# Routing stage of a one-core decoder kernel: residual summed in halves, slot list by word transfers, first expert's weights and gather moved ahead

## The chip, the cores and the metric

One core of one Trainium2 chip. A time is the device time of one execution in microseconds (us); lower is better. A kernel is timed several times, and the median counts. Engines: TensorE (PE; its weight loads PEld), VectorE (DVE), ScalarE (ACT), GpSimd (POOL) and SyncE (SP), which here only issues transfers.

## What is computed

One layer of a decoder over 2048 tokens of width 1024, all in fp32: a mixer (mLSTM and gated linear attention), then a mixture of experts, then a last norm. The part that matters:

```python
h = h + parallel_mixer(rmsnorm(h, norm_mix), ...)         # ends with y @ w_out
h = h + hier_moe(rmsnorm(h, norm_ffn), ...)
# hier_moe: a group (best of 4), then two experts in it (best of 8), 32 experts in all
order = jnp.argsort(eid)                                  # 4096 (token, expert) pairs, sorted by expert
tok_buf = ... .at[pos].set(st)                            # the token of each slot; experts padded to whole blocks
gate, up = jnp.split(xb @ w_gu[e], 2, axis=-1)            # per block of slots
yb = (silu(gate) * up) @ w_down[e]
```

## The kernel before

The program runs in stages with a barrier between them: projection, recurrence, `project_out_and_route` (routing, some 876 to 1150 us), `experts` (1151 to about 2020 us) and `combine`. Every fp32 product is made of three (`mm3`): each operand is split into a high part (ScalarE copies it to fp32r) and a low part (VectorE subtracts), and hi.hi, hi.lo and lo.hi are summed in PSUM.

**Routing.** 16 tiles of 128 tokens. Per tile t TensorE turns y (L1453, 8 transposes, two tiles ahead), multiplies it with `w_out` (L1456: two halves of 512 columns, 24 products each, into `ps_o`), turns the new residual h (L1474), makes the router's logits (L1481, between the fifth and the sixth group of the next tile's first half), the rank of each token within its expert (L1486, L1487) and the slot table (L1492, L1493). VectorE adds the residual in one operation (L1608: `ps_o` + `x_in`, 128x1024; sets `h1_ready`, for which the turn of h and the next tile's projection wait), makes the sum of squares (L1610), places the tile before (`place`, L1666), makes the low part of y (L1585), the normed row (L1617) and the route (L1630).

**The slot table.** `place` knows for each (token, expert) pair its slot: a block and a lane. The table `slots` [128 lanes, 512 blocks] is summed in PSUM (`ps_c`) from products of one-hot matrices: `hots` makes them for the first choice on VectorE and for the second on GpSimd (L1390, L1391), and `table` (L1489) multiplies them, two products of 512 columns per tile. Unused slots stay 0. After the last tile VectorE counts the blocks (L1712 to L1729) and copies the table to `R["slots"]` (L1731). GpSimd also zeroes two blocks of `ys` in memory per tile (L1409).

**Loads.** SyncE loads y and x of the next tiles in a loop (L1432) and behind it all 12 slices of expert 0's weights (L1443). ScalarE stores h and the normed rows; its table set has Ln and Exp.

**Experts.** An expert is 12 slices (8 of `w_gu`, 4 of `w_down`) in `w_stage`, split in 13 pieces (`PIECES`: 5 of the gate columns, 4 of the up columns, 4 of `w_down`); ScalarE makes the high parts (L1930), VectorE the low parts (L1995). SyncE loads the next expert's slice as soon as a slice's pieces are split (L1817). GpSimd gathers the 128 rows of a block by the slot table (L1841), TensorE turns them (L1867), ScalarE and VectorE split them (L1922, L1989). In the first expert VectorE makes five low pieces, then the low part of x, then the others, then the block's own work, and behind it `rows_and_weights` (L2024, L2044): positions and weights for the last stage. An expert has one block or several; 45 blocks ran here.

Of the kernel before, what the change touches and what calls it, by code (L numbers as in the profile page):

```python
# [17 lines left out]
F32 = mybir.dt.float32  # L18
# [6 lines left out]
P = 128  # L25
# [1269 lines left out]
def project_out_and_route(nc, sem, K, x, norm_ffn, w_group, b_group, w_expert, b_expert, w_gu, w_down,  # L1295
                          w_stage, S, R):
# [4 lines left out]
    NBC = NE * (T // P)  # L1301
    with ExitStack() as ctx:
# [6 lines left out]
        w_hi = sb("wo_hi", [P, KC, D], F32R)  # L1309
        w_lo = sb("wo_lo", [P, KC, D], F32R)  # L1310
# [33 lines left out]
        tok1 = sb("tok1_f", [P, 1])  # L1344
# [33 lines left out]
        both_ready, ranked, picked, placed = sem("rt_both"), sem("rt_ranked"), sem("rt_picked"), sem("rt_placed")  # L1378
        hot0_ready, hot1_ready, tabled = sem("rt_hot0"), sem("rt_hot1"), sem("rt_tabled")
# [14 lines left out]
        with nc.Block() as block:  # L1394
            @block.gpsimd
            def _(pool):
# [8 lines left out]
                with pool.Fori(0, NT) as tile:  # L1405
                    row = pool.snap((tile * 2 + NE) * P)
# [12 lines left out]
            def _(sp):  # L1419
                for u in range(2):  # L1420
                    sp.dma_start(y_in[u][:, :], S["y"][u]).then_inc(y_sem[u], 16)
                for u in range(2):
                    sp.dma_start(x_in[u][:, :], x_v[u]).then_inc(x_sem[u], 16)
                with nc.allow_non_contiguous_dma("small router weights"):
# [7 lines left out]
                def step(t, u):  # L1432
                    tile = sp.snap(t)
                    sp.wait_ge(y_turned, t - 1)
                    sp.dma_start(y_in[u][:, :], S["y"][bass.ds(tile, 1)].rearrange("o p d -> (o p) d")).then_inc(y_sem[u], 16)
                    sp.wait_ge(h1_ready, t - 1)
                    sp.dma_start(x_in[u][:, :], x_v[bass.ds(tile, 1)].rearrange("o p d -> (o p) d")).then_inc(x_sem[u], 16)

                with sp.Fori(1, NT // 2) as i:
                    for u in range(2):  # L1440
                        step(2 * i + u, u)
                sp.wait_ge(w_split, KC)
                for i in range(KC + DE // P):  # L1443
                    load_expert_slice(sp, w_gu, w_down, slice(0, 1), i, w_stage).then_inc(w_next, 16)
# [3 lines left out]
            def _(pe):  # L1448
# [7 lines left out]
                def project(t, u, n, k_from=0, k_to=KC):  # L1456

                    if n == 0 and k_from == 0:
                        pe.wait_ge(lo_ready, t + 1)
                        pe.wait_ge(h1_ready, t)  # L1460
# [6 lines left out]
                    if n == 1:  # L1467
                        last.then_inc(out_done, 1)
# [20 lines left out]
                def table(t, first=False, last=False):  # L1489
                    pe.wait_ge(hot0_ready, t + 1)  # L1490
                    pe.wait_ge(hot1_ready, t + 1)
# [8 lines left out]
                def step(t, u, i, has_next):  # L1500
# [4 lines left out]
                    if not fixed or t >= 2:  # L1505
                        table(t - 2, fixed and t == 2)
# [18 lines left out]
                table(NT - 3)  # L1525
                logits(NT - 1)
                table(NT - 2)
# [3 lines left out]
                table(NT - 1, False, True)  # L1531

            @block.scalar
            def _(act):
# [36 lines left out]
                step(NT - 1, 1, False)  # L1571
                act.wait_ge(d_ready, 2 * NT)
# [7 lines left out]
            def _(dve):  # L1580
# [21 lines left out]
                def residual(t, u, i):  # L1602

                    dve.wait_ge(x_sem[u], 16 * i + 16)
                    dve.wait_ge(out_done, t + 1)
# [60 lines left out]
                def place(t):  # L1666
# [16 lines left out]
                    if not (isinstance(t, int) and t == 0):  # L1683
                        dve.wait_ge(hot1_ready, t)
                        dve.wait_ge(tabled, t)
# [4 lines left out]
                                             op0=ALU.mult, op1=ALU.add).then_inc(placed, 1)  # L1690
                    dve.drain()
                    hots(dve, 0, tok).then_inc(hot0_ready, 1)

                def step(t, u, i, first, has_next):
                    residual(t, u, i)
# [5 lines left out]
                    route(t, u)  # L1701

                step(0, 0, 0, True, True)
# [30 lines left out]
def experts(nc, sem, K, w_gu, w_down, w_stage, S, R, norm_final, h1, h1_in, nf):  # L1734
# [17 lines left out]
    with ExitStack() as ctx:  # L1752
# [6 lines left out]
        w_hi = sb("we_hi", [P, NPC, D], F32R)  # L1759
        w_lo = sb("we_lo", [P, NPC, D], F32R)  # L1760
        none = sb("idx_zero", [P, 1], I32)
        tok = sb("idx_tok", [P, 1], I32)
        xg = sb("xg", [P, D])
# [21 lines left out]
        ahead, xg_sem = sem("ex_ahead"), sem("ex_xg")  # L1785
# [3 lines left out]
        down_done, y_ready, y_out = sem("ex_down"), sem("ex_y"), sem("ex_y_out")  # L1789

# [19 lines left out]
        with nc.Block() as block:  # L1810
# [19 lines left out]
            def _(pool):  # L1830
# [4 lines left out]
                def gather(col, b):  # L1835

                    if not isinstance(b, int):
                        pool.wait_ge(x_turned, b)
# [5 lines left out]
                def expert(e):  # L1844
                    first, n = counts(pool, e)
                    if isinstance(e, int):
                        gather(slice(0, 1), 0)
                    else:
# [357 lines left out]
```

## Time and profile before

| | us |
|---|---|
| median of 3 runs | 2090.71 (2090.43 to 2094.93) |
| the profiled execution | 2097.58 |
| its span, first to last instruction | 2096.0 |

| engine | busy us | share of the span |
|---|---|---|
| PE | 1907.0 | 91% |
| PEld | 1611.7 | 77% |
| DVE | 1282.8 | 61% |
| ACT | 1018.3 | 49% |
| POOL | 231.3 | 11% |

The busy time of TensorE is modelled from pipelined products, so a row's duration is longer than the distance between the starts of two rows; distances are what a step costs. In a row of the timeline the bracket at its end tells how long the engine sat idle before it and what released it ("issue": nothing that the profile shows).

### The profile page before, as it was taken

How to read it: one execution, taken by the hardware profiler on the slowest of the kernel's cores; microseconds unless marked ns; L12 is line 12 of the kernel's file. 1: busy time of each engine (PE TensorE's matmuls, PEld its weight loads, DVE VectorE, ACT ScalarE, POOL GpSimd, SP SyncE). 2: the span in 40 equal slices, each digit the busy share in tenths (PEclk: the TensorE clock that was granted, in tenths of full speed). 3: DMA queues.
4: the chain of work that ended last, by engine and by line, in shares of the span. 5: the costliest groups of instructions: out<-in, count | busy, mean ns of one | idle time of the engine just before them, and what ended most of it. 6: DMA issues, size and time to landing. Idle time of an engine off the chain costs nothing. (4 is left out here: it accounts for less than half of the span.)

```text
span 2096.0 us, 33817 instructions
## 1 busy us (share of the span) xinstructions
PE 1907.0 (91%) x10406; PEld 1611.7 (77%) x10407; DVE 1282.8 (61%) x2488; ACT 1018.3 (49%) x1919; POOL 231.3 (11%) x256
## 2 busy tenths in 40 slices
PE   7999999998999799699996799999999999999940
PEld 6888888766888699588885678788888888888830
DVE  4410223477786488756766778666456865684658
ACT  4521334466543477511111577565455765574544
POOL 0000000000000111112323101001101110110034
PEclk9999999999999799899998899999999999999975
DMA  5332212143432599845656699857747995796699
GB/s 171 127 96 70 81 48 71 61 122 103 116 86 61 176 350 359 307 164 190 215 196 251 235 347 361 339 205 287 278 181 267 358 375 187 294 363 231 230 374 374
DMA packets 199232, 456.15 MB, mean 218 GB/s; under 512 B 29744, under 2 KB 87680, under 8 KB 199168
## 3 DMA queue, kind: packets, MB, share of 16 engines
q1 hardware_dynamic: 172240, 357.30, 48.4%
q0 software_dynamic: 15840, 57.68, 7.5%
q10 hardware_dynamic: 11088, 40.38, 4.8%
q8 instruction: 33, 0.54, 0.1%
q14 instruction: 31, 0.25, 0.0%
HBM read 341.31 MB, written 113.98 MB: 217 GB/s over the span
## 5 line engine op out<-in xcount | busy, mean ns | idle before, releaser
L1995 DVE TENSOR_TENSOR we_lo<-w_stage,we_hi 128x1024 fp32r<-128x1024 f32 (+1 forms) x416 | 450.7, 1135 | 53.9 <-ACT we_hi L1930 49.3
L1930 ACT ACTIVATE we_hi<-w_stage 128x1024 fp32r<-128x1024 f32 (+1 forms) x416 | 378.0, 992 | 54.6 <-DMA w_stage<-in_w_gu_dram 54.6
L68 PE MATMUL pe_u<-we_hi,xe_hi 128*128 128x256 f32 x720 | 203.3, 282 | 3.5 <-DVE we_lo L1995 3.5
L69 PE MATMUL pe_u<-we_lo,xe_hi 128*128 128x256 f32 x720 | 199.8, 278 | 0.0
L70 PE MATMUL pe_u<-we_hi,xe_lo 128*128 128x256 f32 x720 | 199.8, 277 | 0.0
L2015 DVE TENSOR_TENSOR hh<-sg,pe_u 128x256 f32<-128x256 f32 x90 | 37.9, 421 | 215.5 <-PE pe_u L70 162.5
L68 PE MATMUL pp<-xT_hi,wp_hi 128*128 128x512 f32 (+1 forms) x416 | 164.7, 396 | 5.3 <-DVE wp_lo L704 4.3
L69 PE MATMUL pp<-xT_lo,wp_hi 128*128 128x512 f32 (+1 forms) x416 | 163.4, 393 | 0.0
L70 PE MATMUL pp<-xT_hi,wp_lo 128*128 128x512 f32 (+1 forms) x416 | 163.1, 392 | 0.0
L68 PE MATMUL pe_g<-we_hi,xe_hi 128*128 128x512 f32 x360 | 144.8, 402 | 16.3 <-DVE we_lo L1995 13.4
L68 PE MATMUL pe_y<-we_hi,hT_hi 128*128 128x512 f32 x360 | 145.7, 405 | 0.0
L68 PEld LDWEIGHTS pe_u<-we_hi,xe_hi 128*128 128x128 f32 x720 | 135.5, 188 | 12.2 <-DVE we_lo L1995 10.5
L69 PE MATMUL pe_g<-we_lo,xe_hi 128*128 128x512 f32 x360 | 143.5, 399 | 0.0
L70 PE MATMUL pe_g<-we_hi,xe_lo 128*128 128x512 f32 x360 | 143.3, 398 | 0.0
L70 PE MATMUL pe_y<-we_hi,hT_lo 128*128 128x512 f32 x360 | 142.2, 395 | 0.0
L69 PE MATMUL pe_y<-we_lo,hT_hi 128*128 128x512 f32 x360 | 142.2, 395 | 0.0
L69 PEld LDWEIGHTS pe_u<-we_lo,xe_hi 128*128 128x128 f32 x720 | 135.9, 189 | 1.7
L70 PEld LDWEIGHTS pe_u<-we_hi,xe_lo 128*128 128x128 f32 x720 | 135.5, 188 | 0.0
L68 PE MATMUL pp<-wp_hi,xT_hi 128*128 128x512 f32 x320 | 127.1, 397 | 2.5 <-DVE xT_lo L718 2.5
L69 PE MATMUL pp<-wp_lo,xT_hi 128*128 128x512 f32 x320 | 125.5, 392 | 0.0
L70 PE MATMUL pp<-wp_hi,xT_lo 128*128 128x512 f32 x320 | 125.3, 392 | 0.0
L1839 POOL TENSOR_TENSOR idx_tok<-slots,idx_zero 128x1 int32<-128x1 int32 x46 | 33.8, 734 | 710.8 <-PE pe_x L1867 709.2
(308 smaller groups left out, 4080.6 us busy)
## 6 DMA issues: line engine op xcount, KB each, us to landing
w_stage<-in_w_gu_dram SPq DMA_DIRECT2D x256, 512.0 KB, 7.4
w_stage<-in_w_down_dram SPq DMA_DIRECT2D x128, 512.0 KB, 11.8
s_ys<-ysb ACTq DMA_DIRECT2D x45, 512.0 KB
s_ys<-zero_y POOLq DMA_DIRECT2D x32, 512.0 KB, 5.3
wp_stage<-in_w_in_dram SPq DMA_DIRECT2D x56, 256.0 KB, 3.6
r_kr<-s_kR SPq DMA_DIRECT2D x16, 640.0 KB, 7.1
r_val<-s_val SPq DMA_DIRECT2D x16, 514.0 KB, 7.8
p_early<-in_x_dram SPq DMA_DIRECT2D x16, 512.0 KB, 3.7
```

The lines of the kernel that those rows point to most:

```text
L68: pe.matmul(out, ah, bh, start=first, stop=False)
L69: pe.matmul(out, ah, bl, start=False, stop=False)
L70: return pe.matmul(out, al, bh, start=False, stop=last)
L1839: pool.tensor_tensor(tok[:, :], R["slots"][:, col], none[:, :], ALU.add)
L1930: act.activation(w_hi[:, k, c], w_stage[:, k, c], ACT.Copy).then_inc(w_hid, 1)
L1995: dve.tensor_tensor(w_lo[:, k, c], w_stage[:, k, c], w_hi[:, k, c].bitcast(F32), ALU.subtract).then_inc(w_split, 1)
L2015: dve.tensor_tensor(hh[:, c], sg[:, c], ps_u[a], ALU.mult).then_inc(h_ready, 1)
```

## The change

- The residual sum of a tile is made of two operations of 512 columns. The first (`residual_half`) waits for the first half of the projection (`first_half`) and stands on VectorE behind the route of the tile before; the second waits for `out_done`, as the whole sum did. TensorE's next projection waits for each half by itself.
- The one-hot products are left for the last two tiles (`NTAIL = 2`), both pairs on VectorE. For the other 14 tiles `place` computes each pair's index into a list in memory (`S["slots"]`, 65536 words, zeroed at the start by one transfer), and GpSimd writes 128 token numbers per choice there with an indirect transfer of single words. SyncE reads the list back when all are in, and the last operation of the stage adds it to the table.
- `w_hi` and `w_lo` of the routing stage and of the experts become one buffer; when the last projection is done ScalarE copies the high parts of expert 0's `w_gu` slices there, still in the routing stage. The slices are loaded one per tile from tile 4 on. In the experts' stage a tiny operation releases those nine pieces.
- GpSimd issues the gather of block 0 at the end of the routing stage.
- `rows_and_weights` runs before the low part of expert 0's first `w_down` piece.
- GpSimd's and SyncE's loops over tiles are written out.

```diff
@@ project_out_and_route: GpSimd
-                with pool.Fori(0, NT) as tile:
+                for tile in range(NT):
...
-                    pool.wait_ge(placed, tile + 1)
-                    pool.tensor_tensor(tok1[:, :], tok[:, :], zero[:, 0:1], ALU.add)
-                    pool.drain()
-                    hots(pool, 1, tok1).then_inc(hot1_ready, 1)
+                    if tile < NT - NTAIL:
+                        if tile == 0:
+                            pool.wait_ge(tab_cleared, 16)
+                        pool.wait_ge(indexed, tile + 1)
+                        for c in range(2):
+                            pool.indirect_dma_start(S["slots"], bass.IndirectOffsetOnAxis(ap=idx[:, tile, c:c + 1], axis=0),
+                                                    tokf[:, tile:tile + 1], None).then_inc(scattered, 16)
                 pool.wait_ge(zeroed, 32 * NT)
+                for u in range(2):
+                    pool.wait_ge(xt_out[u], 8 * NT)
+                pool.wait_ge(slots_ready, 1)
+                pool.indirect_dma_start(xg[:, :], None, S["xt"], bass.IndirectOffsetOnAxis(ap=R["slots"][:, 0:1], axis=0)
+                                        ).then_inc(xg_sem, 16)
@@ SyncE: the list cleared behind the x loads of tiles 0 and 1; then, for t in range(2, NT)
+                sp.wait_ge(zero_made, 1)
+                sp.dma_start(S["slots"].rearrange("(p q d) o -> p q (d o)", p=P, q=2),
+                             zero[:, :].rearrange("p (o d) -> p o d", o=1).to_broadcast((P, 2, D // 4))).then_inc(tab_cleared, 16)
...
-                for i in range(KC + DE // P):
-                    load_expert_slice(sp, w_gu, w_down, slice(0, 1), i, w_stage).then_inc(w_next, 16)
+                    if i >= 0:
+                        load_expert_slice(sp, w_gu, w_down, slice(0, 1), i, w_stage).then_inc(w_next, 16)
+                sp.wait_ge(scattered, 32 * (NT - NTAIL))
+                sp.dma_start(tab[:, :], S["slots"].rearrange("(p c) o -> p (c o)", p=P)).then_inc(tab_in, 16)
@@ TensorE
                     if n == 0 and k_from == 0:
                         pe.wait_ge(lo_ready, t + 1)
+                        pe.wait_ge(h_half, t)
+                    if n == 1:
                         pe.wait_ge(h1_ready, t)
...
-                    if not fixed or t >= 2:
-                        table(t - 2, fixed and t == 2)
...
                 logits(NT - 1)
-                table(NT - 2)
+                table(0, True, False)
@@ ScalarE
                 step(NT - 1, 1, False)
+                act.wait_ge(out_done, NT)
+                act.wait_ge(w_next, 16 * (KC + DE // P))
+                for k in range(KC):
+                    act.activation(w_hi[:, k, :], w_stage[:, k, :], ACT.Copy).then_inc(w_hid, 1)
                 act.wait_ge(d_ready, 2 * NT)
@@ VectorE
-                    dve.tensor_tensor(h1[u][:, :], ps_o[:, :], x_in[u][:, :], ALU.add).then_inc(h1_ready, 1)
+                    c = slice(0, D // 2)
+                    dve.tensor_tensor(h1[u][:, c], ps_o[:, c], x_in[u][:, c], ALU.add).then_inc(h_half, 1)
+
+                def residual(t, u):
+                    dve.wait_ge(out_done, t + 1)
+                    c = slice(D // 2, D)
+                    dve.tensor_tensor(h1[u][:, c], ps_o[:, c], x_in[u][:, c], ALU.add).then_inc(h1_ready, 1)
...
+                    if not (isinstance(t, int) and t >= NT - NTAIL):
+                        dve.tensor_scalar(li[:, :], qi[:, :], P - 1, 9, ALU.bitwise_and, ALU.logical_shift_left)
+                        dve.drain()
+                        dve.tensor_tensor(li[:, :], li[:, :], bi[:, :], ALU.add)
+                        dve.drain()
+                        dve.tensor_copy(idx[:, tile, :].rearrange("p o c -> p (o c)"), li[:, :]).then_inc(indexed, 1)
+                        return
...
                     normed(t, u, i)
                     route(t, u)
+                    if not (isinstance(t, int) and t == NT - 1):
+                        residual_half(t + 1, 1 - u, i + u)
...
-                dve.wait_ge(tabled, NT)
-                dve.tensor_copy(R["slots"][:, :], ps_c[:, :])
+                dve.wait_ge(tab_in, 16)
+                dve.wait_ge(tabled, NTAIL)
+                dve.tensor_tensor(R["slots"][:, :], ps_c[:, :], tab[:, :], ALU.add).then_inc(slots_ready, 1)
@@ experts: ScalarE
-                    for i in range(DP):
-                        w_high(e, i)
-                        if isinstance(e, int) and i == UP - 1:
-                            x_high(0)
+                    if isinstance(e, int):
+                        act.activation(started[:, 0:1], K["one"][:, :], ACT.Copy).then_inc(w_hid, DP)
+                        x_high(0)
+                    else:
+                        for i in range(DP):
+                            w_high(e, i)
@@ experts: VectorE
                     for i in range(UP, DP + 1):
+                        if isinstance(e, int) and i == DP:
+                            rows_and_weights()
                         w_low(e, i)
```

## Rows read from the trace of the kernel before

**Rows 1.** Stretches (us): busy PE, PEld, DVE, ACT, POOL; granted clock; DMA share; GB/s.
```profile
980.00:1000.00 20.00, 20.00 (x114) 17.15 (x113) 14.79 (x50) 2.56 (x6) 8.43 (x10) 1.00 0.63 221
...
1180.00:1200.00 20.00, 17.37 (x103) 14.68 (x102) 18.10 (x26) 13.13 (x17) 1.66 (x2) 1.00 0.61 190
...
1340.00:1360.00 20.00, 20.00 (x127) 17.65 (x125) 8.19 (x12) 6.56 (x10) 2.38 (x2) 1.00 0.93 355
```
**Rows 2.** Timeline, seam of tiles 13 and 14: start us, duration us, engine, line, operation.
```profile
1098.90 1.22 DVE L1608 TENSOR_TENSOR h<-pr_o,xr_in 128x1024 f32<-128x1024 f32 x1 [2.31 <-PE pr_o L70]
...
1099.49 0.48 PE L1492 MATMUL pr_c<-blk_hot,lane_hot 128*128 128x512 f32 x1
...
1100.04 0.18 PE L1486 MATMUL pr_l<-both,below_r 128*128 128x32 f32 x1
...
1100.27 1.07 PE L1474 MATMUL pr_x<-ident,h 128*128 128x128 f32 x8
```
**Rows 3.** All residual sums (source view), and the timeline of tile 1.
```profile
L1608 DVE TENSOR_TENSOR h<-pr_o,xr_in x16: 1223/1224/1225, 898.3 to 1129.9; 128x1024 f32<-128x1024 f32 x16
...
913.84 1.22 DVE L1608 TENSOR_TENSOR h<-pr_o,xr_in 128x1024 f32<-128x1024 f32 x1 [2.70 <-PE pr_o L70]
...
915.21 1.06 PE L1474 MATMUL pr_x<-ident,h 128*128 128x128 f32 x8 [0.47 <-DVE h L1608]
...
929.31 1.22 DVE L1608 TENSOR_TENSOR h<-pr_o,xr_in 128x1024 f32<-128x1024 f32 x1 [2.28 <-PE pr_o L70]
```
**Rows 4.** Timeline of VectorE in tile 1: a hot pair, and two halves from PSUM.
```profile
918.15 0.29 DVE L1390 TENSOR_SCALAR lane_hot<-iota,lane_f 128x128 fp32r<-128x128 f32 x1
...
918.81 1.28 DVE L1585 TENSOR_TENSOR yT_lo<-pr_y,yT_hi 128x512 fp32r<-128x512 f32 x2
```
**Rows 5.** Timeline: GpSimd issues zero stores, VectorE beside it.
```profile
952.51 1.49 POOL L1409 DMA_DIRECT2D s_ys<-zero_y  x2
...
953.46 0.54 DVE L1639 TENSOR_SCALAR gd<-lgt,gm 128x4 f32 x1 [0.53 <-issue]
```
**Rows 6.** Timeline, end of the routing stage.
```profile
1141.46 0.26 ACT L1573 ACTIVATE gex<-gd 128x64 f32<-128x64 f32 x1 [7.41 <-DVE ed L1662]
...
1148.08 0.77 PE L1492 MATMUL pr_c<-blk_hot,lane_hot 128*128 128x512 f32 x1 [5.28 <-POOL blk_hot L1391]
...
1149.31 0.69 DVE L1731 CAST slots<-pr_c 128x512 int32<-128x512 f32 x1 [0.99 <-PE pr_c L1493]
```
**Rows 7.** Timeline, start of the experts' stage.
```profile
1150.91 1.28 ACT L1918 ACT_TABLE_LOAD   x1 [9.09 <-PEq L2151]
...
1152.20 3.99 ACT L1930 ACTIVATE we_hi<-w_stage 128x512 fp32r<-128x512 f32 x5
...
1152.86 1.29 DVE L1995 TENSOR_TENSOR we_lo<-w_stage,we_hi 128x512 fp32r<-128x512 f32 x2 [2.86 <-ACT we_hi L1930]
1153.62 1.50 POOL L1841 DMA_INDIRECT xg<-s_xt,idx_tok  x1 [0.89 <-issue]
1154.33 3.50 DVE L1995 TENSOR_TENSOR we_lo<-w_stage,we_hi 128x1024 fp32r<-128x1024 f32 x3 [0.17 <-ACT we_hi L1930]
1158.50 1.94 PE L1867 MATMUL pe_x<-ident,xg 128*128 128x128 f32 x8 [9.23 <-DMA xg<-s_xt,idx_tok]
...
1163.22 0.77 PE L68 MATMUL pe_g<-we_hi,xe_hi 128*128 128x512 f32 x1 [2.78 <-DVE xe_lo L1989]
```
**Rows 8.** Timelines of DVE, PE and SP, from expert 0 to expert 2.
```profile
1181.52 1.21 DVE L2026 TENSOR_TENSOR ex_pick<-oh,shift 128x1024 f32<-128x1024 f32 x1
...
1185.59 11.51 DVE L1995 TENSOR_TENSOR we_lo<-w_stage,we_hi 128x512 fp32r<-128x512 f32 x11 [0.58 <-ACT we_hi L1930]
...
1186.35 0.49 PE L68 MATMUL pe_g<-we_hi,xe_hi 128*128 128x512 f32 x1 [2.56 <-DVE we_lo L1995]
...
1191.60 4.85 SPq L1292 DMA_DIRECT2D w_stage<-in_w_gu_dram  x8
```
**Rows 9.** Transfers of the routing stage: issue, count, KB each, us to landing.
```profile
norm_ffn_T<-in_norm_ffn_dram SPq DMA_DIRECT2D x1, 4.0 KB, 6.1
```

More of the change, by code:

```diff
@@ L1404, in _ @@
                 pool.wait_ge(zero_made, 1)
-                with pool.Fori(0, NT) as tile:
-                    row = pool.snap((tile * 2 + NE) * P)
+                for tile in range(NT):
+                    row = (tile * 2 + NE) * P
                     pool.wait_ge(y_turned, tile + 1)
@@ L1487, in rank, with table @@
                     pe.matmul(ps_rank, ones[:, :], acc[:, :], start=False, stop=True).then_inc(ranked, 1)
-                def table(t, first=False, last=False):
-                    pe.wait_ge(hot0_ready, t + 1)
-                    pe.wait_ge(hot1_ready, t + 1)
+                def table(n, first=False, last=False):
+                    pe.wait_ge(hot_ready, n + 1)
                     pe.matmul(ps_c[:, :], lane_hot[0][:, :], blk_hot[0][:, :], start=first, stop=False)
@@ L1530, in _ @@
                 pe.matmul(ps_count, ones[:, :], acc[:, :], start=False, stop=True).then_inc(ranked, 1)
-                table(NT - 1, False, True)
+                table(1, False, True)
             @block.scalar
@@ L1689, in place @@
                     dve.scalar_tensor_tensor(out=ln[:, :], in0=bf[:, :], scalar=-float(P), in1=q[:, :],
-                                             op0=ALU.mult, op1=ALU.add).then_inc(placed, 1)
+                                             op0=ALU.mult, op1=ALU.add)
                     dve.drain()
-                    hots(dve, 0, tok).then_inc(hot0_ready, 1)
+                    if t > NT - NTAIL:
+                        dve.wait_ge(tabled, t - (NT - NTAIL))
+                    for c in range(2):
+                        last = hots(dve, c, tok)
+                    last.then_inc(hot_ready, 1)
                 def step(t, u, i, first, has_next):
-                    residual(t, u, i)
+                    residual(t, u)
                     if not first:
@@ L1784, in experts @@
         w_hid, w_split = sem("ex_w_hi"), sem("ex_w_split")
[L1785 removed]
+        ahead = sem("ex_ahead")
         x_turned, x_hi, x_lo = sem("ex_x_turned"), sem("ex_x_hi"), sem("ex_x_lo")
@@ L1789, in experts, with split_of @@
         down_done, y_ready, y_out = sem("ex_down"), sem("ex_y"), sem("ex_y_out")
+        def split_of(w, wd, i):
+            k, c = PIECES[i]
+            return w[:, k, c] if k.start < KC else wd[:, k.start - KC:k.stop - KC, c]
         def counts(eng, e):
@@ L1845, in expert @@
                     first, n = counts(pool, e)
-                    if isinstance(e, int):
-                        gather(slice(0, 1), 0)
-                    else:
+                    if not isinstance(e, int):
                         gather(bass.ds(pool.snap(e * BPE), 1), pool.snap(first))
@@ L2040, in rows_and_weights @@
                     dve.tensor_tensor(R["wt"][:, :, 1], R["wt"][:, :, 0], R["e2"][:, :], ALU.mult)
-                def block_step(e, b, first):
-                    step(e, b, first)
-                    if first and isinstance(e, int):
-                        rows_and_weights()
-                over_blocks(dve, top, block_step)
+                over_blocks(dve, top, step)
 def combine(nc, sem, K, h, h_in, nf, S, R, out):
@@ L2139, in program @@
         "dec": scratch("s_dec", (H, NT)),
+        "slots": scratch("s_slots", (NE * T, 1)),
     }
```

73 lines of the change are left out of this document (38 added, 35 removed).

## The prediction, made before the changed kernel was run

> **What bounds the kernel now.** I read the table by stretches first, then the timeline of the routing stage tile by tile, then its end and the start of the experts. In the routing stage (16 tiles, from 898 to 1130 us) TensorE has no free time at all [rows 1], so only what shortens its own stream, or what it waits for in the gaps that a "busy" row hides, counts there. The tiles are 15.44 us apart: 231.6 us for the 15 steps between the first and the last residual sum [rows 3]. At the seam of two tiles TensorE turns the next y, runs the two products of the slot table, two small rank products, and only then turns the new residual h. In an ordinary tile the sum starts at 1098.90, takes 1.22 us, and TensorE starts to turn h at 1100.27 [rows 2]: h is ready at about 1100.15, the other products end at 1100.27. Both limits lie within 0.15 us of each other. Tile 1 proves it: it has no table products, waits 0.47 us for h instead, and its step is 15.47 us all the same [rows 3]. So neither cutting the table nor splitting the sum is worth anything alone here; together they are.
>
> Behind the last tile comes a serial stretch: from the last sum at 1129.9 [rows 3] to the first expert product at 1163.22 [rows 7], 33.3 us in which TensorE does little. Then experts with one block each, where DMA is the tight resource, until about 1340; from there TensorE is full again for many blocks [rows 1]. What is gained before such a full stretch is kept by it.
>
> **The change part by part. Residual in halves.** The first half of the sum can run while TensorE still multiplies the second half: VectorE has finished the route of the tile before and sits idle 2.31 us before the sum [rows 2]. What stays behind the last product is one half. Its price: two operations of 128x512 from PSUM take 1.28 us together [rows 4], so 0.65 us, plus 0.06 us until TensorE sees it (1098.90 + 1.22 to TensorE's start in tile 1 shows 0.15 us at most: 913.84 + 1.22 to 915.21 [rows 3]). New limit by h: 0.71 us after the sum's old start, before 1.37 us.
>
> **Table products leave the loop.** They take 0.55 us of TensorE's stream per tile (1099.49 to 1100.04 [rows 2]). New limit by TensorE: 1100.27 - 0.55 = 1099.72, 0.82 us after the sum's start; that is the later one. So an ordinary tile gets 0.55 us shorter; there are 12 of them (tiles 2 to 13). Tiles 0, 1 and 14 have fewer products at the seam; they waited for h until 1.37 and can go on at about 0.74: 0.63 us each. Sum for the loop: 12 x 0.55 + 3 x 0.63 = **8.5 us**, with 0.1 us either way per ordinary tile 7.3 to 9.7.
>
> **What takes the table's place.** VectorE drops one pair of hot operations (918.15 to 918.81, 0.66 us [rows 4]) and the two small ones ahead of it, and gets three small integer ones; that is about even, and it has 2.31 us idle of which this change uses 0.55 (shorter tile) and 0.07 (two halves instead of one), leaving about 1.7 us. GpSimd drops three operations and issues two word scatters a tile behind the two zero stores. The nearest row for such an issue is the expert gather, 1.50 us [rows 7]: 3 us a tile, of 14.9, on an engine that otherwise waits. SyncE's queue gets the clear of the slot list ahead of the router weights (a plain issue, of which the first use is the logits of tile 0, long after) and the expert loads spread over tiles 4 to 15 instead of at the end; each follows that tile's own y and x loads, so the next y is a whole tile away. I cost these at nothing; the cover is the 1.7 us of VectorE and the two tiles of lead that the y and x loads have.
>
> **The seam of the stages.** Last tiles: both hot pairs now run on VectorE, twice 0.66 us more on the path (once in the place of tile 14, once in that of tile 15), against 0.6 us won by the half sum and a table that no longer waits 5.28 us for GpSimd's share [rows 6]. The slot copy at 1149.31 moves by -0.5 to +0.7 us; I take 0. It then waits for the list read back, which has been in since some 20 us. ScalarE's eight copies of the first expert's weights cost 1.0 us per 1024 columns (3.99 us for four such [rows 7]), 8 us, and lie in a wait of 7.41 us that ScalarE has there anyway [rows 6]; the exponentials behind them end near 1145, 4 us before the slots.
> The gather of block 0 is issued straight behind the slots instead of at 1153.62 [rows 7]: at about 1150.2, and it lands 4.9 us after its start (1153.62 to 1158.50 [rows 7]), at 1155.1. Against that, GpSimd leaves the stage only after that issue, so all engines start the next stage about 1.4 us later, at 1152.3 instead of 1150.91 (bounds +0.7 and +2.5). There ScalarE loads its table (1.28 us) and releases all nine pieces at once with a tiny operation (0.3 us); VectorE makes the low parts of the gate pieces, 1.29 + 3.50 = 4.8 us [rows 7], then the low part of x (two operations of 128x512 from PSUM, 1.28 us [rows 4]). First product at 1152.3 + 1.6 + 4.8 + 1.3 + 0.3 = 1160.3 against 1163.22: **2.9 us**. VectorE sets this, not the gather (turned and copied by 1158.2). Bounds: if leaving the stage also waits for the gather to land (no row shows whether it does), the stage starts near 1156 and the first product comes at 1163.7, a loss of 0.5; if the issue takes 1.0 us instead of 1.5, a gain of 3.7.
>
> **Rows and weights moved.** The eight operations that make positions and weights now stand behind expert 0's block on VectorE, at 1181.52, and hold up the first low pieces of expert 1 until 1185.59 [rows 8]; TensorE waits 2.56 us for these [rows 8]. In the change they run before the first down piece, at about 1165 to 1169, where VectorE has spare time before it is next needed. Expert 1's pieces then start some 0.5 us after the low part of x: 4.07 - 0.5 = 3.6 us earlier. Expert 2's loads, at 1191.60 [rows 8], are released by those pieces, so they come 3.6 us earlier too, beyond the 2.9 us; the DMA engines were busy only 61% at 1180 to 1200 [rows 1], so there is room. From there the one-block experts hand this lead from one to the next: **3.6 us**. Bounds 0 (DMA eats it) and 4.1.
>
> **Sum.** 8.5 + 2.9 + 3.6 = 15.0 us off the profiled execution: 2097.58 - 15.0 = 2082.6. That one is 0.33% above the median of the runs shown, 2090.71; nothing in the terms scales with that, so I take the same 15 us off the median: 2075.7, said as **2076**.
>
> **Rivals.**
> *B, leaving the stage waits for the gather.* Then the seam gives -0.5 instead of 2.9: 11.5 us in all, 2079. For: GpSimd has never left a stage with a gather on the way in this trace. Against: gathers are waited for by their semaphore everywhere else.
> *C, VectorE becomes the bound of the tile.* While GpSimd issues the two zero stores (952.51), VectorE waits 0.53 us and the operation takes 0.54 us [rows 5]. Two scatters more at the same rate cost 0.6 to 1 us, under the 1.7 us left; at over 1.7 us per tile the loop's gain shrinks by the excess. With 2.2 us: 0.5 us lost in each of 13 tiles, 6.5 us, 2082. The Trainium skill (GPSIMD Engine Reference, Key points) says that GpSimd shares its SBUF interfaces with VectorE, in contention with VectorE operations of two SBUF inputs or in a two-port mode; by that rule the scatters slow VectorE only where they meet such operations, and the row at 953.46 agrees that a meeting costs about half a microsecond.
> *D, the expert loads absorb the lead.* If the loads of expert 1 are not through when expert 2's are released, the 3.6 us turn into a wait for DMA: 2079.5. Against: the 61%.
> *E, slower: the words queue up.* The slots wait for all 28 scatters and a read of the list. The last scatter is issued some 10 us before the last sum, the slots come 19.4 us after it (1149.31 - 1129.9): less 6 us for the read, 23 us of cover. The nearest row is a load of 1024 single words: 6.1 us to landing [rows 9]. If a pair of scatters took longer than the 14.9 us of a tile, the excess p would pile up 14 times; slower than before by 0.2% begins at 14p = 23 + 15 + 4, p = 3.0, 9.0 us per scatter. At 9.5 us each (p = 4.1) it would be 57 - 23 - 15 = 19 us slower, 2110. Against: 128 words are an eighth of that row's, and transfers of a queue overlap. The Trainium skill (DMA: Bandwidth & Descriptors, Rules for kernel authors) speaks against this part: many small transfers should be gathered into one, since under 64 KB one pays mostly overhead; its fixed 2 us per transfer (Anatomy of one DMA) would make an estimate of 4 us for a pair, which fits in a tile. No row here shows a scatter of words.
> *F, nothing to see:* h is not early because the first half starts late, and the seam's parts cancel: 2087 to 2093.
>
> **How the numbers follow.** Forecast (12.5 to 17.5 us off) 0.55; B 0.12; D 0.12; C 0.09; F 0.08; E 0.04. The bounds of the terms add to 17.5 us off at best (9.7 + 3.7 + 4.1) and to 6.8 at worst without E and F (7.3 - 0.5 + 0). Range 2072 to 2084: it holds the forecast, B, D and C. A measurement of this kernel can tell 0.2%, 4.2 us, from no change. Faster by more: forecast, B, C and D, 0.88, less 0.01 for C at its worst; same 0.08; slower 0.05.
>
> **What would show it.** Right: residual halves of 0.65 us with the second one directly behind the last product; sums 14.9 us apart, not 15.4; no L1492 products in the loop; the indirect issue of block 0 behind the slots and the first expert product 30 us after the last sum; expert 1's first product without a wait behind expert 0's last; expert 2's loads 6 us closer to the last sum. Wrong: VectorE without idle time before its halves (C), a long wait of the slots for the list (E), a stage start at 1156 less the loop's gain (B), ScalarE waiting longer for loads at expert 2 (D).

## The result and the profile after

The changed kernel takes 2086.58 us (median of 11 runs), the kernel before 2090.71 us in 11 runs made beside it. The ratio on record is 0.9965, 95% interval [0.9954, 0.9976]: 7.3 us off (5.0 to 9.6), half of the forecast 15, and the time lies outside the range. The size is less sure than this interval says: the two medians lie 4.1 us apart and the two means 6.0, and the record does not tell how the ratio weighs the runs. The profiled execution takes 2086.58 us, its span is 2084.9.

The residual sums of the changed kernel, by source view (second half, then first half; duration min/median/max in ns, first and last start), answer to [rows 3]:

```profile
L1630 DVE TENSOR_TENSOR h<-pr_o,xr_in x16: 691/692/693, 897.4 to 1121.2; 128x512 f32<-128x512 f32 x16
its engine sat idle before it (us, times) until:
  PE pr_o L70: 26.6, 16
who waited for it (us, times):
  PE pr_x L1489: 1.5, 2
...
L1624 DVE TENSOR_TENSOR h<-pr_o,xr_in x16: 684/692/692, 892.9 to 1118.8; 128x512 f32<-128x512 f32 x16
```

15 steps take 1121.2 - 897.4 = 223.8 us, 14.92 each, where they took 231.6. TensorE waits for h at two tiles only. The seam of two tiles in the timeline, against [rows 2]:

```profile
1091.38 0.69 DVE L1630 TENSOR_TENSOR h<-pr_o,xr_in 128x512 f32<-128x512 f32 x1 [1.44 <-PE pr_o L70]
...
1091.97 0.26 PE L1501 MATMUL pr_l<-both,below_r 128*128 128x32 f32 x1
1092.08 0.26 PE L1502 MATMUL pr_l<-acc,ones_r 128*128 128x32 f32 x1
...
1092.22 1.07 PE L1489 MATMUL pr_x<-ident,h 128*128 128x128 f32 x8
```

TensorE turns h 0.84 us after the sum starts; before, 1.37. VectorE still has 1.44 us of idle time ahead of the second half. The word scatters (source view):

```profile
L1420 POOL DMA_INDIRECT s_slots<-tokf,slot_idx x28: 995/1050/1820, 917.0 to 1112.6; - x28
...
DMA to landing us min/median/max: 2.2/4.7/5.9
```

The seam of the stages, in the timeline, against [rows 6] and [rows 7]:

```profile
1139.93 0.68 DVE L1765 TENSOR_TENSOR slots<-pr_c,slot_tab 128x512 int32<-128x512 f32 x1
1141.47 1.01 POOL L1426 DMA_INDIRECT xg<-s_xt,slots  x1 [24.82 <-DVE slots L1765]
1147.41 1.28 ACT L1954 ACT_TABLE_LOAD   x1 [11.43 <-PEq L2188]
1147.41 0.10 POOL L1870 MEMSET idx_zero<- 128x1 int32 x1 [4.93 <-POOLq L2188]
1147.60 1.94 PE L1903 MATMUL pe_x<-ident,xg 128*128 128x128 f32 x8 [8.54 <-PEq L2188]
...
1148.94 4.70 DVE L2033 TENSOR_TENSOR w_lo<-w_stage,w_hi 128x512 fp32r<-128x512 f32 x5 [8.33 <-ACT ex_started L1971]
...
1153.56 1.28 DVE L2027 TENSOR_TENSOR xe_lo<-pe_x,xe_hi 128x512 fp32r<-128x512 f32 x2
...
1155.08 0.76 PE L68 MATMUL pe_g<-w_hi,xe_hi 128*128 128x512 f32 x1 [5.54 <-DVE xe_lo L2027]
...
1159.29 1.22 DVE L2067 TENSOR_TENSOR ex_pick<-oh,shift 128x1024 f32<-128x1024 f32 x1
...
1162.62 0.17 DVE L2081 TENSOR_TENSOR wt<-wt,e 128x16 f32<-128x16 f32 x1
...
1179.55 4.58 SPq L1292 DMA_DIRECT2D w_stage<-in_w_gu_dram  x8
```

The slots come 18.7 us after the last sum (19.4 before), do not wait for the list, and the gather follows them. But the next stage starts only at 1147.41, 5.94 us after the gather's issue. The first expert product comes 1155.08 - 1121.24 = 33.8 us after the last sum; before, 33.3. The gather lands 4.3 us after its issue, near 1145.8: the stage starts when x is there, and then x waits for VectorE, which first makes the low parts of the weights; from the start of the stage to the first product it is 7.7 us. Rows and weights lie at 1159.29, and expert 2's loads come 12.05 us earlier than at [rows 8], 8.14 of it by the first product and 3.9 beyond.

So the change leads by 12 us at expert 2, in these two executions, and by 16.6 where TensorE becomes full. (A full block is one in which TensorE is never idle. The profiled execution of before was slow in between: 193.2 us from the first product to the first full block, against 184.4 to 188.7 in three other executions with the old place of rows and weights.) Only 11.1 us of difference in span are left, so some 5 us are lost again where nothing was changed. The place is above all the 48 up products of a block. The first one, and the first instruction behind the last, in the timeline of the changed kernel:

```profile
1486.88 0.28 PE L68 MATMUL pe_u<-w_hi,xe_hi 128*128 128x256 f32 x1
...
1492.52 0.41 PE L1910 MATMUL pe_h<-ident,hh 128*128 128x128 f32 x2
```

and of the kernel before:

```profile
1501.80 0.28 PE L68 MATMUL pe_u<-we_hi,xe_hi 128*128 128x256 f32 x1
...
1507.25 0.43 PE L1874 MATMUL pe_h<-ident,hh 128*128 128x128 f32 x2
```

5.64 us against 5.45, and 5.63 to 5.70 in nearly every full block. What moved is an address: the new buffer `ex_started` lies ahead of the turned x (`xe_hi`, `xe_lo`) and shifts it and all behind it by 32 bytes.

### The profile page after: what moved, and what is told of

It reads as the page before. It is cut to its first block and busy times, and to the rows that moved or that the text cites. A ratio compares the mean times of both kernels' runs of the same rounds, so it can differ in the third digit from the quotient of the medians.

```text
span 2084.9 us, 33513 instructions
## 1 busy us (share of the span) xinstructions
PE 1906.2 (91%) x10378; PEld 1613.8 (77%) x10379; DVE 1276.6 (61%) x2480; ACT 1017.6 (49%) x1919; POOL 220.7 (11%) x235
## 5 line engine op out<-in xcount | busy, mean ns | idle before, releaser
L2033 DVE TENSOR_TENSOR w_lo<-w_stage,w_hi 128x1024 fp32r<-128x1024 f32 (+1 forms) x288 | 298.6, 1099 | 33.8 <-ACT w_hi L1966 21.6
L1966 ACT ACTIVATE w_hi<-w_stage 128x1024 fp32r<-128x1024 f32 (+1 forms) x279 | 245.0, 965 | 46.9 <-DMA w_stage<-in_w_gu_dram 46.9
L68 PE MATMUL pe_u<-w_hi,xe_hi 128*128 128x256 f32 x720 | 204.8, 284 | 2.9 <-DVE w_lo L2033 2.6
L69 PE MATMUL pe_u<-w_lo,xe_hi 128*128 128x256 f32 x720 | 201.7, 280 | 0.0
L70 PE MATMUL pe_u<-w_hi,xe_lo 128*128 128x256 f32 x720 | 201.7, 280 | 0.0
L2033 DVE TENSOR_TENSOR wd_lo<-w_stage,wd_hi 128x1024 fp32r<-128x1024 f32 x128 | 154.7, 1217 | 14.6 <-ACT wd_hi L1966 14.4
L68 PE MATMUL pe_g<-w_hi,xe_hi 128*128 128x512 f32 x360 | 144.7, 402 | 11.3 <-DVE w_lo L2033 5.7
L68 PE MATMUL pe_y<-wd_hi,hT_hi 128*128 128x512 f32 x360 | 146.0, 406 | 0.0
L69 PE MATMUL pe_g<-w_lo,xe_hi 128*128 128x512 f32 x360 | 143.5, 399 | 0.0
L70 PE MATMUL pe_g<-w_hi,xe_lo 128*128 128x512 f32 x360 | 143.4, 398 | 0.0
```

The costliest lines, as they stand in the source:

```text
L68: pe.matmul(out, ah, bh, start=first, stop=False)
L69: pe.matmul(out, ah, bl, start=False, stop=False)
L70: return pe.matmul(out, al, bh, start=False, stop=last)
L1966: act.activation(split_of(w_hi, wd_hi, i), w_stage[:, k, c], ACT.Copy).then_inc(w_hid, 1)
L2033: dve.tensor_tensor(split_of(w_lo, wd_lo, i), w_stage[:, k, c], split_of(w_hi, wd_hi, i).bitcast(F32), ALU.subtract).then_inc(w_split, 1)
```

## The experiments

**The loop.** The halves undone in the changed kernel, and the halves alone in the kernel before:

```diff
 a_whole: the changed kernel
...
-                    c = slice(0, D // 2)
-                    dve.tensor_tensor(h1[u][:, c], ps_o[:, c], x_in[u][:, c], ALU.add).then_inc(h_half, 1)
...
-                    c = slice(D // 2, D)
-                    dve.tensor_tensor(h1[u][:, c], ps_o[:, c], x_in[u][:, c], ALU.add).then_inc(h1_ready, 1)
+                    dve.tensor_tensor(h1[u][:, :], ps_o[:, :], x_in[u][:, :], ALU.add).then_inc(h1_ready, 1)
 b_halves: the kernel before
...
-                    dve.tensor_tensor(h1[u][:, :], ps_o[:, :], x_in[u][:, :], ALU.add).then_inc(h1_ready, 1)
+                    c = slice(0, D // 2)
+                    dve.tensor_tensor(h1[u][:, c], ps_o[:, c], x_in[u][:, c], ALU.add).then_inc(h_half, 1)
...
+                    c = slice(D // 2, D)
+                    dve.tensor_tensor(h1[u][:, c], ps_o[:, c], x_in[u][:, c], ALU.add).then_inc(h1_ready, 1)
```

> The changed kernel with the residual in one operation of 128x1024 behind the whole projection, as before the change; the table products stay out of the loop. Theory (two limits at the seam of two tiles that lie within 0.15 us of each other, so that taking the table products away alone leaves the one by h): TensorE waits some 0.4 to 0.5 us for h in every tile, sums 15.35 to 15.45 us apart, as before. Rival (the table products alone were the bound): 14.9 us apart.

> The kernel before, with the residual in two halves and nothing else. Theory (the same two limits): the table products still lie ahead of the turn of h, so an ordinary tile stays at 15.3 to 15.45 us; only tiles 0, 1 and 14, which have fewer products at the seam, become some 0.6 us shorter, so the last sum comes about 1.9 us earlier in all, up to 1.5 more if the 0.1 us per tile counts. Rival (the late h alone was the bound): 14.9 us apart.

Source view of the sum in a_whole:

```profile
L1625 DVE TENSOR_TENSOR h<-pr_o,xr_in x16: 1223/1224/1226, 896.1 to 1128.3; 128x1024 f32<-128x1024 f32 x16
...
  PE pr_x L1487: 8.8, 16
```

and of the second half in b_halves:

```profile
L1618 DVE TENSOR_TENSOR h<-pr_o,xr_in x16: 690/692/693, 897.0 to 1126.5; 128x512 f32<-128x512 f32 x16
```

Without the halves a step is 232.2 / 15 = 15.48 us and TensorE waits for h in all 16 tiles, 8.8 us in sum, 0.3 to 0.5 us in an ordinary tile. With the halves alone the 15 steps take 229.5 us, 2.1 less than before; 1.7 of it lies in the three tiles with fewer products at the seam, whose steps are 14.9 us, while the others stay at 15.4. Neither part alone gives the 7.8 us; both limits are real.

**The seam.** The gather issued one barrier later, as GpSimd's first instruction of the experts' stage, and the gather waited for by hand at the end of the routing stage:

```diff
 a_gather_first: the changed kernel
                 pool.wait_ge(zeroed, 32 * NT)
-                for u in range(2):
-                    pool.wait_ge(xt_out[u], 8 * NT)
-                pool.wait_ge(slots_ready, 1)
-                pool.indirect_dma_start(xg[:, :], None, S["xt"], bass.IndirectOffsetOnAxis(ap=R["slots"][:, 0:1], axis=0)
-                                        ).then_inc(xg_sem, 16)
...
+                pool.indirect_dma_start(xg[:, :], None, S["xt"], bass.IndirectOffsetOnAxis(ap=R["slots"][:, 0:1], axis=0)
+                                        ).then_inc(xg_sem, 16)
                 pool.memset(none[:, :], 0).then_inc(y_out, 16)
 a_landed: the changed kernel
                 pool.indirect_dma_start(xg[:, :], None, S["xt"], bass.IndirectOffsetOnAxis(ap=R["slots"][:, 0:1], axis=0)
                                         ).then_inc(xg_sem, 16)
+                pool.wait_ge(xg_sem, 16)
```

> The changed kernel, with the gather of block 0 issued as GpSimd's first instruction of the experts' stage instead of at the end of the routing stage. Theory (leaving the stage waits until the gather has landed): the experts' stage starts 0.9 us after the slots instead of 6 us, VectorE sets the first product again, which comes about 30 us after the last residual sum instead of 33.8; 3 to 4 us faster than the changed kernel, ratio 0.9948. Rival (leaving takes long for another reason, such as the longer list of semaphores): the stage starts as late as in the changed kernel and the gather lands later: no gain, or 2 us slower than the changed kernel.

> The changed kernel with one wait more: GpSimd waits at the end of the routing stage until the gather of block 0 has landed, before it leaves the stage. Theory (leaving the stage waits for that landing anyway): the next stage starts 5.9 us after the issue of the gather, as without the wait, 6.5 us at most, and the first expert product stays 33.8 to 34.4 us after the last residual sum. Rival (after any indirect transfer GpSimd takes some 5 us to leave the stage, landed or not): the wait of 4.3 us and the 4.9 us of idle time add, the stage starts about 10 us after the issue, the first product comes 38 us after the last sum.

Timeline of a_gather_first:

```profile
1141.40 0.68 DVE L1760 TENSOR_TENSOR slots<-pr_c,slot_tab 128x512 int32<-128x512 f32 x1
1143.04 1.28 ACT L1951 ACT_TABLE_LOAD   x1 [5.05 <-PEq L2185]
1143.78 1.01 POOL L1865 DMA_INDIRECT xg<-s_xt,slots  x1 [25.10 <-POOLq L2185]
...
1148.09 1.94 PE L1900 MATMUL pe_x<-ident,xg 128*128 128x128 f32 x8 [7.57 <-DMA xg<-s_xt,slots]
...
1151.19 1.29 DVE L2024 TENSOR_TENSOR xe_lo<-pe_x,xe_hi 128x512 fp32r<-128x512 f32 x2 [1.92 <-ACT xe_hi L1956]
...
1152.72 0.77 PE L68 MATMUL pe_g<-w_hi,xe_hi 128*128 128x512 f32 x1 [2.69 <-DVE xe_lo L2024]
```

Now the stage starts 0.96 us after the slots end (6.8 in the changed kernel), the low parts of the weights are made while the gather flies, and the first product comes 1152.72 - 1123.2 = 29.5 us after the last sum. One part of the expectation missed: not VectorE but the gather sets the first product here, as VectorE sits idle 1.92 us until x is there. It takes 2080.65 us, ratio 0.9942 [0.9924, 0.9961]. Timeline of a_landed:

```profile
1139.49 1.01 POOL L1426 DMA_INDIRECT xg<-s_xt,slots  x1 [24.53 <-DVE slots L1766]
1146.31 1.28 ACT L1955 ACT_TABLE_LOAD   x1 [12.03 <-PEq L2189]
```

6.82 us from the issue to the next stage with the wait by hand, 5.94 without it: 0.9 us more, a little over what the theory allowed, and far from the rival's 10. So GpSimd does not leave the stage before its gather has landed, whether it is told to wait or not.

The traces also name the instruction that waits. At the end of a stage each engine runs an instruction called DRAIN; source views of GpSimd's in the changed kernel and in a_landed, and of the DRAIN that the program has behind the gather in a_gather_first (duration in ns, start):

```profile
L1397 POOLq DRAIN  x1: 5230/5230/5230, 1141.3 to 1141.3; - x1
...
L1397 POOLq DRAIN  x1: 1292/1292/1292, 1144.1 to 1144.1; - x1
...
L1868 POOLq DRAIN  x1: 4454/4454/4454, 1143.6 to 1143.6; - x1
```

In the changed kernel it ends at 1146.48, 0.67 us behind the landing, and the next stage starts 1.6 us behind the landing. Both distances are the same in a_align, a_last and a_whole, where the gather takes 4.17 to 4.30 us to land: the stage's start follows the landing, not the issue. In a_landed the gather has landed before, and the DRAIN takes 1.29 us. In a_gather_first the wait is still there, in the program's own DRAIN behind the gather, which ends 0.08 us behind the landing; but there it holds up GpSimd alone, and VectorE makes low parts meanwhile. So it is GpSimd's DRAIN that waits for the gather, and the end of a stage is one place that has one.

**Rows and weights alone.**

```diff
 b_rows: the kernel before
                     for i in range(UP, DP + 1):
+                        if isinstance(e, int) and i == DP:
+                            rows_and_weights()
                         w_low(e, i)
...
-                    if first and isinstance(e, int):
-                        rows_and_weights()
```

> The kernel before, with positions and weights moved ahead of the low part of expert 0's first down piece, and nothing else. Theory (they held up expert 1's first low pieces by 4.07 us, and the loads of expert 2 behind these): from the first expert product to expert 2's loads 24.4 us, as in the changed kernel, not the 28.4 of before; the one-block experts hand on 3.5 to 4 us, so the full blocks begin that much earlier: a ratio of 0.998. Rival (the loads are bound by DMA and absorb the lead): the loads come earlier, but the time from the first product to the end of the one-block experts stays, and the ratio is 1.000.

Timelines of TensorE and SyncE in b_rows:

```profile
1164.62 0.77 PE L68 MATMUL pe_g<-we_hi,xe_hi 128*128 128x512 f32 x1 [2.69 <-DVE xe_lo L1989]
...
1189.31 1.73 SPq L1292 DMA_DIRECT2D w_stage<-in_w_gu_dram  x2
```

24.7 us from the first product to expert 2's loads instead of 28.4: 3.7 us. 2086.49 us, ratio 0.9986 [0.9977, 0.9995], 2.9 us (1.0 to 4.8). By the time, the loads don't eat the whole lead. The trace of b_rows does not show it arrive: from its first product to its first full block it takes 185.2 us, and the four executions with the old place take 184.4 to 193.2.

**The up products.** The kernel before unchanged, to see how its executions differ; the same with 32 unused bytes ahead of the turned x; the changed kernel with that place 64 bytes on; and the changed kernel with the new buffer behind all others, so that x lies where it lay:

```diff
 b_shift32: the kernel before (b_again: nothing changed)
+        pad = sb("ex_pad", [P, 8])
         xT_hi = sb("xe_hi", [P, KC, P], F32R)
 a_align: the changed kernel
-        started = sb("ex_started", [P, 3])
+        started = sb("ex_started", [P, 16])
 a_last: the changed kernel; a_last_first: the same with a_gather_first's edit
-        started = sb("ex_started", [P, 3])      # ahead of xe_hi
...
         den = sb("ex_den", [P, NT])
+        started = sb("ex_started", [P, 3])      # behind ex_den
```

> The kernel before, unchanged, looked at a second time. Theory: the distance of the 48 up products of a block (128x256) is a property of the program, so it is 5.45 us again in the two-block experts, and two such experts are 36.3 us apart. Rival: it differs from execution to execution; then values near 5.63 (as the changed kernel showed) can appear here too. Open besides: the one-block experts before 1340 us were 20.8 us apart in the first look at this kernel and 20.1 us in the changed one; if that is a matter of the execution, this look shows something between.

> The kernel before, with a buffer of 32 bytes per partition that nothing uses laid ahead of the turned x, so that turned x and h stand at the very addresses that they have in the changed kernel (32 past a multiple of 64). Theory (address): up products 5.63 us instead of 5.45, two-block experts 36.75 us apart, the whole 5 to 7 us slower than before (ratio 1.003). Rival: no difference, ratio 1.000.

> The changed kernel, with only the little buffer of the tiny releasing operation made 64 bytes long instead of 32 per partition, so that the turned x and h (stationary operands of the experts' products) start at a multiple of 64 bytes again, as in the kernel before. Theory (address): the up products fall back from 5.63 to 5.45 us per block, two-block experts from 36.75 to 36.3 us, and the whole gets about 6 us faster than the changed kernel: ratio to before 0.9935. Rival (the weights in two pairs of tensors, or other code): the up products stay at 5.63, ratio 0.9965 as the changed kernel.

> The changed kernel, with nothing altered but the place of the small buffer that releases the first expert's pieces: it stands behind the other buffers of the experts' stage, so the turned x lies at the address that it had before the change. Theory (the 32 bytes by which this buffer shifted the turned x slow the 48 up products of a block): the up products of the blocks in which TensorE is full take 5.45 us, some of them 5.65, as in the kernel before, not 5.63 to 5.70 in all; two such blocks are 36.3 to 36.5 us apart, not 36.75; over the some 30 full blocks 3 to 5 us come back, a ratio of about 0.994 to the kernel before. Rival (the new addresses of the weights, which the change also moved, or something else in it): 5.63 to 5.70 stays, and the ratio stays at 0.9965.

> The same, and in addition the gather of block 0 is GpSimd's first instruction of the experts' stage, not its last of the routing stage. Theory (leaving a stage waits until the gather has landed, and the shifted x slows the up products, two independent losses): first expert product 29.5 us after the last residual sum, up products of 5.45 to 5.65, and the two gains add: about 4 us for the seam and 3 to 5 for the up products, 2078 to 2080, a ratio of 0.992 to 0.993. Rival (the lead of the seam is lost again before the full blocks, or the up products don't come back): 2081 to 2084.

Up products of a full block, first one and first instruction behind, in b_shift32:

```profile
1494.82 0.28 PE L68 MATMUL pe_u<-we_hi,xe_hi 128*128 128x256 f32 x1
...
1500.51 0.40 PE L1875 MATMUL pe_h<-ident,hh 128*128 128x128 f32 x2
```

and in a_last:

```profile
1484.24 0.28 PE L68 MATMUL pe_u<-w_hi,xe_hi 128*128 128x256 f32 x1
...
1489.68 0.43 PE L1910 MATMUL pe_h<-ident,hh 128*128 128x128 f32 x2
```

5.69 us in the kernel before with nothing but the shift, 5.44 in the changed kernel without it. Three more versions, made from a_last_first, ask whether it is x or what lies behind it, and how it goes on: 32 bytes between `xe_lo` and `sg` (behind_x), and x with all behind it 64 bytes ahead and 128 bytes later.

> The version with the gather first in the experts' stage and the turned x at its address of before, with 32 unused bytes behind the low part of the turned x: so x stays, and h, the turned h and y of the experts lie 32 bytes later, where the changed kernel has them. Theory (it is the address of the turned x, which the up products load as their stationary operand): 5.45 to 5.65 us per 48 up products, as without the shift. Rival (the address of what lies behind it, the gate's result or the turned h): 5.63 to 5.70.

> The same version with the turned x and all behind it 64 bytes ahead of the address of before. In the runs so far the up products took 5.45 or 5.65 us there, 5.63 to 5.70 at 32 bytes later and 5.69 to 5.77 at 64 bytes later. Theory (the pace follows the address step by step in this direction): 5.45 or below in all blocks, two blocks 36.3 us apart, some 2 us faster than the version it is made from. Rival (that address was a good spot by itself): 5.6 to 5.8 us.

> The same version with the turned x and all behind it 128 bytes later than the address of before. Theory (the pace follows the address step by step): 5.7 us or more in all blocks. Rival (it repeats with some power of two of at most 128 bytes): 5.45 to 5.65 us, as where it is made from.

Groups of a full block (from their first product to the first instruction behind them) and the distance of 15 full blocks (from the first up product of the first one to that of the sixteenth), us:

| turned x at | kernels | up | gate | down | 15 blocks |
|---|---|---|---|---|---|
| its place of before | before, b_again, b_halves, b_rows, a_last, a_last_first | 5.45 or 5.65 | 5.60 | 5.68 | 272.4 to 274.2 |
| + 32 bytes | after, b_shift32, a_whole, a_gather_first, a_landed | 5.63 to 5.70 | 5.62 | 5.70 | 275.8 to 276.5 |
| + 64 bytes | a_align | 5.69 to 5.77 | 5.57 to 5.60 | 5.65 to 5.67 | 275.6 |
| - 64 bytes | x_64_ahead | 5.75 | 5.44 | 5.55 | 272.4 |
| + 128 bytes | x_128_behind | 5.44 or 5.66 | 5.49 | 5.58 | 271.7 |
| its place, h and y + 32 | behind_x | 5.45 or 5.65 | 5.60 | 5.68 to 5.70 | 274.4 |

The first two lines hold for both kernels, so it is the address and not the change. (The stationary operand of a product is the one that TensorE loads before the other streams past it.) In behind_x up and gate, whose stationary operand is the turned x, keep the pace of the place of x, so what lies behind x is not what slows them. Down, whose stationary operand is the turned h, moves towards the pace of the shifted h, but only by 0.02 us, so that each group follows the operand that it loads is shown for x and only hinted at for h. My first guess, that x only had to start at a multiple of 64 bytes, fell with a_align; so did a pace that goes on step by step in one direction, with x_64_ahead and x_128_behind. A period of 128 bytes is not shown either: up takes the same two values there, gate 5.49 and not 5.60. Why one place has two values stays open: b_again, the kernel before once more, has 5.65 in over half of its full blocks, where the first profile has 5.45 in nearly all.

In times: b_shift32 2095.55 us, ratio 1.0016 [1.0004, 1.0028]; a_align 2083.11 us, 0.9955 [0.9939, 0.9972]; a_last 2078.79 us, 0.9955 [0.9942, 0.9968]; a_last_first **2073.11 us, 0.9932 [0.9919, 0.9945]**, the best of the timed versions, and faster than both kernels. b_shift32 is 3.3 us slower (0.8 to 5.9), where 5 to 7 were expected; a_last gives back some 2 us, where 3 to 5 were. Single executions: b_again 2096.06, a_whole 2089.07, b_halves 2083.01, behind_x 2078.63, x_64_ahead 2073.8, x_128_behind 2072.62, a_landed 2080.3; executions of one kernel differ by as much as these, so only their traces are used.

## Why the forecast was wrong, step by step

**The loop: right that both limits had to move, a little too large in size.** 8.5 us forecast, 7.8 measured. a_whole and b_halves show that both parts were needed. The limit by h was sized too small: a half takes 0.69 us, not 0.65, and at the seam shown TensorE starts 0.15 us after its end (1091.38 + 0.69 to 1092.22), as in tile 1 of [rows 3], not 0.06. So h counts from 0.84 us, not 0.71, and has met TensorE's own limit, forecast at 0.82. That TensorE alone sets the tile, as forecast, is not what the trace shows: in 8 of the 13 tiles from tile 1 to 13 it turns h at 0.84 us with 0.14 us since its last small product, in 5 at 0.81 with 0.11.

**Work put in the table's place: right.** A scatter takes 1.05 us to issue and lands in 4.7 (medians), so a pair fits well in a tile and the slots don't wait for the list (E falls); VectorE keeps 1.44 us ahead of the second half (C falls). The price that the forecast put on C, half a microsecond for each meeting with GpSimd, rested on one row: in the 12 other tiles in which the operation of [rows 5] runs beside the zero stores it takes 0.23 to 0.24 us, not 0.54. The Trainium skill (DMA: Bandwidth & Descriptors, Anatomy of one DMA) puts 2 us of fixed time on a transfer; the fastest scatter lands in 2.2 us, the median is over twice that.

**The seam of the stages: the step that failed.** The forecast took the next stage to start 1.4 us later, right behind the gather's issue, and the first product 2.9 us earlier. The runs show rival B: GpSimd's DRAIN waits for the gather's landing, the stage starts 5.94 us after the issue, and the first product is 0.5 us later. I had named this case and taken it for unlikely, because gathers are waited for by their semaphore everywhere else, and had said that no row shows it. The trace of the kernel before has the row: in its last stage, `combine`, GpSimd leaves with its last gathers on the way (timeline, then source view of the DRAIN):

```profile
2076.16 0.94 POOL L2076 DMA_INDIRECT f_y<-s_ys,pos  x1 [0.30 <-issue]
...
L2068 POOLq DRAIN  x1: 14115/14115/14115, 2073.9 to 2073.9; - x1
```

The last issue is over at 2077.1, the gather lands at 2086.7, and the DRAIN lasts until 2088.0.

The loss of 0.5 us is the bound's number, but not its sum: 1156 and the 8.0 us within the stage make 1164.0, a loss of 0.8. Measured, the gather landed in 4.3 us, not 4.9, the stage started 1.6 us behind it, not 0.9, and its inner sum was 7.7 us, not 8.0, with VectorE setting it as said. a_gather_first comes out at 29.5 us, where the forecast had 30, but by another path, as there the gather sets the first product: that these two numbers agree is luck.

**Rows and weights: right as far as expert 2's loads.** 3.6 us forecast; 3.9 there in the change, 3.7 in b_rows. That the lead is then handed on rests on the time of b_rows alone, 2.9 us (1.0 to 4.8): D as a whole falls by it, and a part of D stays possible.

**The term that was missing.** The forecast let the full blocks hand the lead on unchanged, a loss put at nothing without a row for it. They lost some: 15 blocks take 275.8 us in the changed kernel and 273.5 in a_last, and with the second such stretch it is 4.9 us by these two traces. By the times it is less: 3.3 us (0.8 to 5.9) for the shift in b_shift32, and 2 us between the changed kernel and a_last, whose intervals overlap. No term priced what a new buffer does to the addresses behind it.

The sum with the measured terms: 7.8 - 0.5 + 3.7 - (2 to 5) = 6 to 9 us, against 7.3 (5.0 to 9.6) by the ratio and 4.1 by the medians. With both losses mended, a_last_first is 14.2 us faster than before (11.5 to 16.9): about the 15 us that the forecast gave the change.

## What to carry to other kernels

A gather issued on GpSimd as the last thing of a stage was not hidden by the barrier here: the DRAIN at the stage's end waited for its landing. Issued first thing behind the barrier, it was mostly covered by the other engines' starting work (VectorE still waited 1.9 us). Before you say that no row shows a case, look through the other stages of the trace: here the last one had it. After adding even a small buffer, compare the pace of products that were not touched: where TensorE is full, 0.2 us per block made 2 to 5 us of some 30 blocks, as much as a moved wait. And where two limits lie within a tenth of a microsecond, cost both edits together and test each alone.

## What the runs showed of the hardware that was not expected

GpSimd's DRAIN waited for an indirect gather to land: it ended 0.67 us behind the landing at the end of a stage (changed kernel, a_align, a_last, a_whole) and 0.08 us behind it within one (the five versions with the gather first), and the gather's issue alone took 1.0 us. Whether a transfer of another queue would hold a stage in the same way wasn't tried.

The pace of the products changed with the address of their stationary operand: by shifts of 32 to 128 bytes the 48 products of 128x256 took 5.44 to 5.77 us, the 24 of 128x512 5.44 to 5.62 (gate); down took 5.54 to 5.71. What in the chip does it stays open. TensorE's clock has no part in it: it is granted at 1.00, the 2.4 GHz level, in either case, as the stretches of the changed kernel and of a_last show (busy PE, PEld, DVE, ACT, POOL; granted clock; DMA share; GB/s). Nor does the load on DMA explain it: the slower block, 5.64 us, has the lower share, 0.73, and the faster one, 5.44 us, has 0.88.

```profile
1480.00:1500.00 20.00, 20.00 (x117) 17.32 (x116) 14.85 (x17) 11.72 (x15) 2.36 (x2) 1.00 0.73 269
```

```profile
1480.00:1500.00 20.00, 20.00 (x117) 17.30 (x116) 12.25 (x15) 9.14 (x13) 2.36 (x2) 1.00 0.88 325
```

The Trainium skill (Advanced Engine Details and Errata, SBUF Cachelines) puts SBUF's cacheline at 16 bytes; all shifts here are whole multiples of that, so the cacheline alone does not tell them apart, and the measurement does.
